# Seven products for all gate/up chunks of two more runs, with weights and their sums kept in DRAM, and norm roots as exp(-0.5 ln)

## The edit

Runs 1 and 5 do all 22 chunks with seven products, where they did 10 and 5. They take neither raw weights nor GpSimd sums: runs 0 and 4, which use the same weights on the other half of the tokens, write each chunk's bf16 weights and its four weight sums to a DRAM buffer (two DMAs of 512 KB from the SP queue), and runs 1 and 5 load them back as two loads of 512 KB, each filling one of the four slots (gate weights with sums 1 and 2; up weights with sums 3 and 4). Run 0 makes the sums also for the six chunks of its first quarter, which it multiplies plainly. Run 4's three leading chunks and the first chunk of runs 3 and 7 are now done with seven products too.

The first token sum overwrites a part of the normed tile; the others get a buffer of their own. Token sums thus leave the mixer's buffers. In runs 1 and 5 the second of the hidden tile's factors is moved from its accumulator to SBUF, and one product per chunk goes to GpSimd. Some quarters use tanh in place of silu. A fourth staging tile is added, and the DMA descriptor scratch is set to 2048.

The norm's 1/sqrt is made on ScalarE as exp(-0.5 ln(v)), in place of a ScalarE root and a VectorE reciprocal, except in the last norm; activation tables are loaded by explicit instructions.

```diff
+DGE = 2048
+KEPT = {1: 0, 5: 4}
-BLOCKED = {0: (1, 2, 3), 1: (2, 3), 2: (3,), 3: (0, 1, 2, 3), 4: (0, 1, 2, 3), 5: (3,), 6: (3,), 7: (0, 1, 2, 3)}
+BLOCKED = {0: (1, 2, 3), 1: (0, 1, 2, 3), 2: (3,), 3: (0, 1, 2, 3), 4: (0, 1, 2, 3), 5: (0, 1, 2, 3), 6: (3,), 7: (0, 1, 2, 3)}
+RANK = {"addx": 0, "addq": 0, "qhid": 0, "qglu": 0, "scale": 2, "square": 2}
+CALM = {0: (1, 2, 3), 1: (3,), 2: (3,), 3: (0, 1, 2, 3), 4: (0, 1, 2, 3), 5: (3,), 6: (3,), 7: (0, 1, 2, 3)}
...
-        o = self.op("act", "root", h, t_act(n, 1), [s.op], [bank], table="sqrt")
-        o = self.op("dve", "recip", h, 0.15 + n / 160.0, [o], [bank])
+        o = self.op("act", "root", h, t_act(n, 1), [s.op], [bank], table="sqrt" if tail else "ln")
+        if tail:
+            o = self.op("dve", "recip", h, 0.15 + n / 160.0, [o], [bank])
+        else:
+            o = self.op("act", "invroot", h, t_act(n), [o], [bank], table="exp", cls=-1)
...
+    def kept_load(self, run, c):
+        made, raw = run.kept.made[c]
+        for kind in ("load_qa", "load_qb"):
+            ld = Load(kind, len(self.fw_loads), c=c, run=run)
+            ld.old = self.fw.take(ld)
+            self.fw_loads.append(ld)
+            ld.op = self.op("pool", kind, ld, 0.57, [made.R, raw.stash], [ld.old], lag=0.5, nbytes=128 * 4096)
...
+    def keep(self, s, sh):
+        run, ld = s.run, s.load
+        ld.keep = True
+        c = sum(QUARTERS[:s.c]) + s.j
+        raw = self.op("sp", "stash", (s, 0), 0.1, [ld.op], [ld.old], nbytes=524288)
+        sums = self.op("sp", "stash", (s, 1), 0.1, [s.pe_op], [sh], nbytes=524288)
...
+    def sums_only(self, run, ld, q, j):
+        s = Step("sums", j=j, c=q, run=run, load=ld)
+        sh, four = self.wsums(s, ld, [])
+        s.prevs = (sh,)
+        self.keep(s, sh)
...
-                    quad = fast and (q, j) != (0, 0)
-                    if quad and j == 0:
+                    if fast and j == 0 and q > 0:
                         ld = head
                     else:
-                        ld = self.fw_load(run, "load_gu", c0 + j, 0, 0)
-                        if quad:
+                        ld = self.quad_load(run, c0 + j)
+                        if fast:
                             self.quad(run, ld, q, j)
+                        elif run.n == 0:
+                            self.sums_only(run, ld, q, j)
...
-            self.ffn(r[1], part=1)
+            self.ffn(r[1])
+            self.mbank.shy = True
             self.mixer(mix[2 * l])
-            self.ffn(r[1], part=2)
+            self.mbank.shy = False
...
-    nc = bass.Bass("TRN2", target_bir_lowering=False)
+    nc = bass.Bass("TRN2", target_bir_lowering=False, dynamic_dma_scratch_size=DGE)
+    stash_d = nc.dram_tensor("stash", [DEPTH * NFC, 2, 128, 2048], BF16, kind="Internal").ap()
```

More of the change, by code:

```diff
@@ L233, in take @@
         h = Hold(self, owner)
-        h.careful = anywhere and owner.c in owner.run.fast
+        h.careful = self.shy or anywhere and owner.c in owner.run.fast
         if anywhere:
@@ L268, in __init__, with settled @@
         self.turn = -1
+    def settled(self):
+        s = self.owner
+        if s.kind == "down":
+            return all(x.up.prevs[3].place >= 0 for x in s.slots if x.kind in ("qq", "qr"))
+        return s.kind not in ("qp", "qs", "qq", "qr") or s.up.prevs[3].place >= 0
 @dataclasses.dataclass(eq=False, repr=False)
@@ L344, in __init__ @@
         self.xw = {(b, k): self.land[x_piece(b, k)] for b in range(NB) for k in range(8)}
-        self.runs = [Run(n=i, fast=BLOCKED[i], **r) for i, r in enumerate(RUNS)]
+        self.runs = [Run(n=i, fast=BLOCKED[i], calm=CALM[i], **r) for i, r in enumerate(RUNS)]
+        for a, b in zip(self.runs, self.runs[1:]):
+            b.back = a
+        for a, b in KEPT.items():
+            self.runs[a].kept = self.runs[b]
         for r in self.runs:
@@ L494, in gate_up @@
         ld.users.append(u)
+        if lu is not ld:
+            lu.users.append(u)
     def gate_pair(self, run, ld0, ld1, q, t):
@@ L524, in token_sums @@
         s.up = self.tb.take(s)
-        m = run.mix
         after = self.h_ops(run.norm, run.tiles[0][0], run.tiles[1][1])
-        if m is not None:
-            after += [m.unit[m.zb1 - 1, 1, 0].pe_op, m.unit[m.zb1 - 1, 1, 1].pe_op, m.gm[m.zb1 - 1].op, m.gm[m.zb1 - 1].mm_op]
+        s.slots = tuple(u for u in run.hid.values() if u.kind == "up" and u.c < min(run.fast))
         n = 4 * 512
-        o1 = self.op("dve", "tsum", (s, 1), 0.2 + n / 1920.0, after, [s.up], cls=0)
+        o3 = self.op("dve", "tsum", (s, 3), 0.2 + n / 1920.0, after, [s.up], cls=0)
+        o1 = self.op("dve", "tsum", (s, 1), 0.2 + n / 1920.0, after + [o3] + [u.pe_op for u in s.slots], [s.up], cls=0)
         o2 = self.op("dve", "tsum", (s, 2), 0.2 + n / 1920.0, [o1], [s.up], cls=0)
-        o3 = self.op("dve", "tsum", (s, 3), 0.2 + n / 1920.0, after, [s.up], cls=0)
         o4 = self.op("dve", "tsum", (s, 4), 0.2 + n / 1920.0, [o2], [s.up], cls=0)
@@ L544, in quad @@
         hs = self.h_ops(run.norm, run.tiles[0][0], run.tiles[1][1])
-        sh = self.sb.take(s)
         m = run.mix
[L547 to L551, removed]
+        calm = q in run.calm
+        if run.kept is None:
+            pvs = [m.pv[m.zb1 - 1, gi].op for gi in range(2)] if m is not None else []
+            sh, (s1, s2, s3, s4) = self.wsums(s, ld, pvs)
+            la = lb = ld
+            wa = wb = sh
+        else:
+            la, lb = ld, ld.pair
+            sh = None
+            wa, wb = la.old, lb.old
+            s1 = s2 = la.op
+            s3 = s4 = lb.op
         more = self.fbank.more
@@ new lines, in quad @@
+        Y = sty if side else S
+        sl1 = self.op("act", "qsilu", s.R, t_act(n), [m2], [P, sta], table=run.mode_at(q))
+        if not calm:
+            sl1 = self.op("dve", "qglu", s.R, t_dve(n), [sl1], [P, sta])
+        m7 = self.op("pe", "m7", s, t_mm(n, 4), [s3, T[2], cp2], [R, wb, th])
+        m3 = self.op("pe", "m3", s, t_mm(n, 4), [s4, cp2], [Q, wb])
+        c22 = self.op("dve", "c22", s, t_dve(n), [m7, cp3], [R, Y, stb], cls=-1)
+        m4 = self.op("pe", "m4", s, t_mm(n, 4), [T[3], c22, lb.op], [R, th, lb.old])
@@ L571, in quad @@
+        aq = self.op("dve", "addq", s, t_dve(n), [m3, cp3] + ([c22] if side else []), [Q, stb])
+        if side and not calm:
+            aq = self.op("pool", "qmul", s.Q, t_pool(n), [aq, c22], [Y, stb])
+        sl2 = self.op("act", "qsilu", s.Q, t_act(n), [aq, c22], [stb] if side else [Q, stb], table=run.mode_at(q))
+        if not calm and not side:
+            sl2 = self.op("dve", "qglu", s.Q, t_dve(n), [sl2], [Q, stb])
         ends = self.ends(run, q)
         s.R.op = self.op("dve", "qhid", s.R, t_dve(n), [sl1, m4] + ends, [R, sta])
-        s.Q.op = self.op("dve", "qhid", s.Q, t_dve(n), [sl2, c22] + ends, [S, stb])
+        s.Q.op = self.op(*(("pool", "qhid", s.Q, t_pool(n)) if side and calm else ("dve", "qhid", s.Q, t_dve(n))), [sl2, c22] + ends, [Y, stb])
@@ L574, in quad @@
         run.hid[q, j, 0], run.hid[q, j, 1] = s.R, s.Q
         ld.users.append(s)
-        s.prevs = (sh, P, Q, R, S, eb, sta, stb)
+        if lb is not ld:
+            lb.users.append(s)
+        s.prevs = (sh, P, Q, R, S, sta, stb, sty)
+        if any(b.kept is run for b in self.runs):
+            self.keep(s, sh)
     def down(self, run, ld, q, G, d, tiles, t):
@@ L584, in down @@
         f = self.fbank.take(s, q in run.fast)
+        f.behind = self.fbank.more.asked - 2
         s.prevs = (f,)
@@ L609, in ffn @@
                 lds = [self.fw_load(run, "load_gu", c0 + j, 0, 0) for j in range(j0)]
-                for t in range(len(tiles)):
+                if fast and j0:
+                    for j in range(j0):
+                        self.quad(run, lds[j], q, j)
+                    for j in range(j0):
+                        self.gate_up(run, lds[j], q, j, 2)
+                for t in range(0 if fast else len(tiles)):
                     paired = j0 and run.n == 0
@@ L615, in ffn @@
                         self.gate_up(run, lds[j], q, j, t)
+                if run.n == 0 and q == 0:
+                    for j in range(j0):
+                        self.sums_only(run, lds[j], q, j)
                 for j in range(j0, G):
-                    quad = fast and (q, j) != (0, 0)
-                    if quad and j == 0:
+                    if fast and j == 0 and q > 0:
                         ld = head
                     else:
-                        ld = self.fw_load(run, "load_gu", c0 + j, 0, 0)
-                        if quad:
+                        ld = self.quad_load(run, c0 + j)
+                        if fast:
                             self.quad(run, ld, q, j)
-                    for t in range(2 if quad else 0, len(tiles)):
+                        elif run.n == 0:
+                            self.sums_only(run, ld, q, j)
+                    for t in range(2 if fast else 0, len(tiles)):
                         self.gate_up(run, ld, q, j, t)
```

(98 more changed lines are left out.)

288 lines of the change are left out of this document (197 added, 91 removed).

## The program it belongs to

```python
def rms_norm(x, g):
    y = x * lax.rsqrt(jnp.mean(x * x, axis=-1, keepdims=True) + EPS)
    return y * g

def swiglu(h, w_gate, w_up, w_down):          # 1024 -> 2816 -> 1024
    return (jax.nn.silu(h @ w_gate) * (h @ w_up)) @ w_down

for l in range(2):
    x = x + 0.5 * swiglu(rms_norm(x, ffn1_norm[l]), ...)
    z = rms_norm(x, mix_norm[l]) @ w_in[l]     # 1024 -> 1536
    # window attention, chunked gMLP and causal pooling on z's columns
    x = x + y @ w_out[l]
    x = x + 0.5 * swiglu(rms_norm(x, ffn2_norm[l]), ...)
return rms_norm(x, final_norm)
```

## Baseline

| | |
|---|---|
| time, median of 3 | 2303.82 us (2301.42 to 2305.11) |
| profiled execution, slowest core | span 2298.3 us |
| all cores | 2290.7 to 2298.3 us |
| TensorE busy | 2234.7 us, 97% |
| VectorE, ScalarE, GpSimd busy | 60%, 42%, 50% |
| granted TensorE clock, mean | 0.994 to 0.997 |
| chain that ended last | PE 88%, DMA 5%, issue 2%, POOL 2% |

### Profiler output for the unedited kernel

How to read it: one execution, slowest core, us unless ns; L and a number is a source line. 1 busy time by engine, 2 the same in 40 slices (tenths; PEclk the granted TensorE clock), 3 DMA queues, 4 the chain that set the end, 5 groups by cost and what they waited for, 6 DMA issues and landing times.

```text
span 2298.3 us, 44431 instructions; the slowest of 8 cores (2290.7 to 2298.3 us)
## 1 busy us (share of the span) xinstructions
PE 2234.7 (97%) x13453; PEld 1185.4 (52%) x13453; DVE 1390.4 (60%) x2570; ACT 955.8 (42%) x2066; POOL 1147.3 (50%) x1352
## 2 busy tenths in 40 slices
PE   6999999999999999999999999999999999999997
PEld 3555566565555454455555555554544655444444
DVE  6654566766555657664457445657577476756446
ACT  3332346524346424432234223474244652335234
POOL 2555424656424646655446454336464164367653
PEclk9999999999999999999999999999999999999998
DMA  7654535344544545544444444444445454357544
GB/s 178 119 91 72 81 63 85 64 72 71 87 65 76 80 76 82 79 74 69 78 66 74 75 75 72 71 87 79 78 77 86 69 90 78 55 85 148 90 73 112
DMA packets 112134, 189.84 MB, mean 83 GB/s; under 512 B 44320, under 2 KB 78240, under 8 KB 111520
## 3 DMA queue, kind: packets, MB, share of 16 engines
q0 software_dynamic: 67760, 166.22, 44.8%
q1 hardware_dynamic: 43728, 20.00, 3.6%
q10 hardware_dynamic: 416, 0.79, 0.1%
HBM read 329.83 MB, written 8.39 MB: 147 GB/s over the span
## 4 chain that ended last, share of the span: by engine, by line
PE 88%; DMA 5%; issue 2%; POOL 2%; DVE 1%; ACT 1%; SPq 0%; POOLq 0%; DVEq 0%; ACTq 0%
PE PS L1521 26%; PE PS L1535 25%; PE PS L1479 22%; PE PS L1601 5%; PE PS L1677 5%; DMA s_PTs<-s_Pm 4%; PE PS L1610 2%; PE PS L1499 1%; POOL s_Pm L2450 1%; PE PS L1627 1%; DMA s_X<-xT 1%; DMA s_FW<-wgu 1%; PE PS L1643 0%; SPq L2544 0%; ACT s_Eb L1936 0%
## 5 line engine op out<-in xcount | busy, mean ns | idle before, releaser
L1521 PE MATMUL PS<-s_aT,s_FW 128*128 128x512 bf16 (+3 forms) x3600 | 683.6, 344 | 0.3 <-DVE s_X L2079 0.2
L1479 PE MATMUL PS<-s_H,s_FW 128*128 128x512 bf16 (+2 forms) x3680 | 617.9, 320 | 1.4 <-DMA s_FW<-wgu 1.3
L2079 DVE SCALAR_TENSOR_TENSOR s_X<-PS,s_X 128x512 f32<-128x512 f32 (+3 forms) x656 | 376.2, 596 | 223.7 <-PE PS L1521 219.6
L1521 PEld LDWEIGHTS PS<-s_aT,s_FW 128*128 128x128 bf16 x3600 | 327.0, 98 | 316.8 <-issue 5.2
L1479 PEld LDWEIGHTS PS<-s_H,s_FW 128*128 128x128 bf16 x3680 | 318.3, 98 | 271.0 <-issue 4.6
L2362 POOL TENSOR_TENSOR s_PTs<-s_FW 128x512 bf16<-128x512 bf16 x204 | 230.9, 1150 | 160.9 <-DMA s_FW<-wgu 97.2
L1810 ACT ACTIVATE s_sqb<-s_X 128x768 bf16<-128x768 f32 (+2 forms) x167 | 125.8, 772 | 243.2 <-DVE s_X L2079 111.6
L2302 POOL DMA_DIRECT2D s_FW<-wdn x128 | 94.5, 738 | 248.1 <-PE PS L1535 151.0
L1803 ACT ACTIVATE s_stm<-PS 128x512 f32<-128x512 f32 x204 | 121.7, 597 | 230.3 <-DVE PS L2049 203.0
L1535 PE MATMUL PS<-s_H,s_FW 128*128 128x512 bf16 x816 | 207.9, 379 | 1.3 <-DMA s_FW<-wgu 0.9
L1535 PE MATMUL PS<-s_QT,s_PTs 128*128 128x512 bf16 x816 | 204.5, 379 | 1.3 <-POOL s_PTs L2362 1.1
(11 more groups left out here) (120 smaller groups left out, 2887.8 us busy)
## 6 DMA issues: line engine op xcount, KB each, us to landing
s_FW<-wgu POOLq DMA_DIRECT2D x176, 512.0 KB, 5.7
s_FW<-wdn POOLq DMA_DIRECT2D x64, 384.0 KB, 4.9
s_FW<-wdn POOLq DMA_DIRECT2D x64, 320.0 KB, 4.5
s_MW<-win POOLq DMA_DIRECT2D x24, 512.0 KB, 5.3
s_MW<-wout POOLq DMA_DIRECT2D x16, 512.0 KB, 5.4
out<-s_X SPq DMA_DIRECT2D x6, 768.0 KB, 7.1
s_X<-xT POOLq DMA_DIRECT2D x4, 768.0 KB, 22.5
s_X<-xT POOLq DMA_DIRECT2D x2, 1536.0 KB, 34.5
```

Of the source, the lines that this page charges most:

```text
L1479: ins = e.matmul(fb(s)[:, 0:n], lhsT=FW[:, s.load.slot, o + k * 128:o + (k + 1) * 128], rhs=H[:, k, s.a0 * 128:s.a1 * 128], start=k == 0, ...
L1521: ins = e.matmul(fb(s)[:, 0:n], lhsT=FW[:, s.load.slot, w0 + j * 128:w0 + (j + 1) * 128], rhs=aT[:, j, l0:l0 + n], start=j == 0, stop=j == ...
L2079: e.scalar_tensor_tensor(out=xs(s.a0, s.a1, s.d), in0=tv(fb(s)[:, 0:n]), scalar=0.5 if r.mode_at(s.c) == "silu" else 0.25, in1=xs(s.a0, s. ...
```

## A guess before measuring

The prediction took TensorE to bound the kernel where the change acts: 29 us of columns saved less 7 us given back (4 first quarter, 2 token sums, 1 mixers) is 22 us, so 2282 us, range 2270 to 2302.

## On the chip

Change in run time: +1.6%.

The kernel after the change takes 2341.11 us (median of 5; undisturbed runs 2338.29 to 2341.51). Over the kernel before the ratio is 1.0157, 95% interval 1.0137 to 1.0178: slower by about 36 us.

A forecast was written before the change was run, and what follows sets the result against it.

The forecast's parts named there:

- TensorE bounds the kernel, and a matmul of 512 columns that another follows takes 216 ns; 34 chunks save 0.86 us each, 29 us: Gate/up chunks newly in seven products: 28 matmuls in place of 32 on the same 1024 tokens, together 29 us saved.
- columns removed there are time removed: Feed-forward quarters: TensorE is busy almost without a break (120.00 of 120 us early in the first), so fewer columns save time.
- The mixers beside the longer stretches cost 1 us more: Mixers beside longer quad stretches: they already leave TensorE 5 us idle in 60; 1 us more was allowed.
- Write-back is affordable in the steady state, DMA share 0.50, and costs 4 us in the first 60: 44 chunks' DRAM writes and reloads: at most some 19 points of DMA share; first quarter's sums and held slots, 4 us.
- Reading back as two loads through four slots: Rival: TensorE waits about 1 us on each of 44 stored or reloaded chunks, 35 to 45 us, 2313 us; slower 0.14.
- Opening chunks wait 2 us for token sums: Chunks that open a run: they now wait for token sums before their second product, 2 us in all.
- Norm roots off the path: The norm's changed roots: claimed to be off the path, with no time put on them.

The follow-up runs named there:

- run 5: A stretch of the kernel itself, beside a mixer, not a follow-up: 17 more chunks in seven products, weights reloaded; 315.0 us before the change, 321.1 after.
- run 3: A stretch of the kernel itself, not a follow-up: 1 more chunk in seven products; 241.4 us before the change, 240.3 after.
- run 7: A stretch of the kernel itself, not a follow-up: 1 more chunk in seven products; 218.7 us before the change, 221.4 after.

## Review

### Why the prediction was wrong

The forecast was 2282 us, faster; the kernel took 2341 us, 1.0157 times (1.0137 to 1.0178) the time before, which is 36 us slower. The main cause of the slowdown is the write-back of weights and sums to DRAM, with the sums that the kernel's first six chunks (the first quarter of run 0) get only for it. It was priced at 4 us and costs about 35: with the writes cut to 16 KB (for all but one chunk a layer) and the first quarter's sums left out, the kernel is at 1.0006 of the time before, from 1.0157, and 0.0151 x 2304 us is 35 us. The products themselves save their columns, but beside the mixers nearly all of that is given back in waits. Roughly, as the terms come from separate runs: 29 us of columns saved, against 35 us for the write-back, 25 given back beside the mixers and 6 for the small descriptor scratch, is 37 us slower; 36 were measured.

- *TensorE bounds the kernel, and a matmul of 512 columns that another follows takes 216 ns; 34 chunks save 0.86 us each, 29 us.* The columns are right: counted from the trace they fell by 29.6 us. What failed is the step from columns to time, "columns removed there are time removed".
- *The mixers beside the longer stretches cost 1 us more.* This step failed. In runs 1 and 5, the second halves of the first and third feed-forwards, where 29 of the 34 chunks are and the mixers run beside them, columns fell by 25 us and the rest of TensorE's time (its stretch less its columns at 2.4 GHz) rose by 32 us. With plain products put back in those quarters 26 of the 32 us went and the whole time stayed (1.0141 against 1.0157); with the writes made small it stayed as well (1.0071 with plain products, 1.0068 with seven). So the term of 1 us measured about 25. Seven products need copies and sums between products from ScalarE and VectorE, and in these runs one elementwise product a chunk from GpSimd; the mixer's score, exponential and mask chain uses the same three. TensorE's waits in run 5 are on both sides: 6.0 + 3.1 us of the mixer for its exponentials, 6.3 us of the seven products for copies, sums and the hidden tile's product; before the change all its waits there came to 3.8 us. TensorE was 97% busy before, and these rows fit that plain products had filled the mixer's gaps.
- *Write-back is affordable in the steady state, DMA share 0.50, and costs 4 us in the first 60.* This step failed, and it is the largest mis-sized term: 35 us in place of 4 turn the forecast gain of 22 us into a loss of 9 by themselves. It was priced as bandwidth averaged over the whole kernel (at most 19 points of DMA share), but the writes lie in runs 0 and 4, the first halves of the same feed-forwards, where the share went from 0.50 to 0.81 behind the first quarter and from 0.45 to 0.77, while the queues' shares over the whole span rose by 6.6 points. And the trace shows it act through buffers. There are two buffers for weight sums. Each is held until its 512 KB are written, 6.4 us at the median and up to 20.6 us beside the loads of the start. GpSimd waited 44.7 us for that, and weight loads stand behind the sums in its queue: the fifth and sixth chunk's went out at 64.06 us, 11.4 later than before. Cutting the sums' writes alone gave back 17 us, cutting the raw weights' too, 20 us; leaving out the first quarter's sums with their remaining write gave another 14 us. How much of this is held buffers and how much the volume was not separated. The Trainium skill (PSUM — Partial Sum Buffer, Engine vs sequencer instructions) calls GpSimd's queue strict FIFO; the trace agrees, with the load issued at 64.06 us right behind the last sums of 57.79 us and the norm's sums after them.
- *The clock.* The forecast had no term for it. Ahead of its drained end the profiled core was granted 1.2 instead of 2.4 GHz in six stretches, 31 us together, against one of 3.4 us before; each followed some 7 us in which TensorE was busy for only 1.8 to 5.2. TensorE was busy for 25.0 us of them, against 3.3 us, so by estimate some 11 us of the span were lost in this way. They fit as a part of the terms above: with the writes cut and the first quarter's sums left out, two stretches of 3.4 us were left.
- *Reading back as two loads through four slots.* The forecast feared it as the way to the other side, 35 to 45 us in waits on stored or reloaded transfers. It was right that held buffers leave the loads late, and near in size for the write-back (35 us); the place was wrong, as TensorE waited 0.9 us in all for reloaded weights and GpSimd's sums waited for their writes. Its time, 2313 us, was 28 us short, as the loss beside the mixers was not in it. A reload lands in 4.0 us at the median, against 6.4 for a converting load.
- *Opening chunks wait 2 us for token sums.* Not shown as a cost: none of TensorE's waits in the trace is put down to a token sum. The rest of run 3 didn't rise (5.2 to 5.0 us), that of run 7 rose by 3.6 us, by what stays open.
- *Norm roots off the path.* Not tried by itself. Runs 3 and 6, which have neither write-back nor many new chunks, have the same rest as before within 1.5 us, so nothing speaks against it. VectorE's busy time fell from 1390.4 to 1341.7 us and ScalarE's rose from 955.8 to 1044.2; no run separates what the norm roots have in that.
- *The descriptor scratch* was left out of the sum without a reason. Alone on the kernel before it costs 0.28% (0.16 to 0.40), 6 us.

### What to carry to other kernels

Price a write-back by who holds the buffer until it has landed, and by what stands behind that wait in the same engine's queue; an average share of the DMA engines does not tell that. When a bound engine's work is cut beside a latency-bound chain, ask what fills the chain's gaps afterwards: the plain products here followed each other without a gap, and the ones with copies in their middle waited for the engines that the chain uses. Before building on a saved transfer, try the plan with the transfer made tiny, which here left the kernel 0.68% slower than before, and with the first quarter's sums gone as well only level with it.

### What the runs showed of the hardware

A descriptor scratch of 2048 makes GpSimd's own DMA issue stand still: at the start three loads of x were issued after idle times of 8.02, 1.65 and 2.34 us that no semaphore explains, where the kernel before issued them back to back, and the whole kernel was 0.28% slower. The Trainium skill (SBUF — State Buffer, SBUF size: 192, 224, or 256?) describes this scratch as the ring for the descriptors of GpSimd's DMAs, with 16 KiB a partition; that GpSimd waits for room in that ring would explain the gaps, and no run here shows the ring itself.

Writes of 512 KB from SBUF to DRAM landed in 6.4 to 7.3 us at the median, reads of the same bytes back without conversion in 4.0 us. The difference is not shown to be one of direction: the writes fell in stretches with a DMA share of 0.77 to 0.86, the reads in stretches with 0.46 to 0.51, and the four full writes that were left when the others were cut to 16 KB, and the first quarter's sums left out, landed in 4.5 (weights) and 5.3 us (sums) at the median.
